# A decoder step on eight cores: the first weights of the forget gate are loaded earlier, and the second half of the queries is computed behind the first forget tile

## The chip, the cores and the metric

The kernel runs on the eight cores of one Trainium2 chip. All eight run the same program on different data: core c has 128 of the 1024 prompt positions as its own, with the positions before them as context, and one of the eight samples. The cores exchange nothing. The metric is device time in microseconds of the slowest core, the median of several executions.

Each core has a TensorE (PE in the rows; PEld is its weight load), a VectorE (DVE), a ScalarE (ACT), a GpSimd (POOL) and a SyncE (SP) that issues the loads. Each engine executes its own list of instructions in order and waits at semaphores.

## The reference

One layer, for a prompt and for a group of samples. Cut to what the change touches:

```python
xn = RMSNorm_pre(x);  z = xn @ w_in
aq, ak, av, ag, bq, bfg, bi, bg, cu, cg, mg = split_in(z)
# branch B (HGRN2), 8 heads with a state of 128x128
f = lb + (1 - lb) * sigmoid(bfg);  kin = 1 - f
S_t = diag(f_t) S_{t-1} + kin_t (x) i_t;   o_t = S_t^T q_t
```

`bq`, `bf` (in the reference `bfg`) and `bi` are three blocks of 1024 columns of one product. `lb` comes from `hgrn_lb_logits`. Branches A (attention) and C (pooling), the gates, the branch projections, the merge and the last projection follow, and none of them is touched.

## The kernel before, in words

**Units and quarters.** A unit is 512 columns of a weight matrix with all 1024 rows; `bq0` and `bq1` are the two units of `bq`, and so on. It is loaded in four quarters of 512 KB (256 rows each). `stream()` (L123) lists the units in the order in which they are loaded; SyncE goes through that list with `load_upto` (L334). A quarter goes into one of `NR` = 8 raw slots in turn, so a load waits until the quarter eight places ahead in the list has been used.

**Light and heavy units.** A light unit (`light_quarter`, L378) is multiplied directly in f32, for the 136 own positions: 64 matrix instructions as the profile counts them, 16 to a quarter. A heavy unit (`bf0`, `bi0`, `bf1`, `bi1`) runs over all 1032 positions as three products of fp32r halves. ScalarE rounds the quarter to its high half (`hi_upto`, L349), and VectorE (odd quarters of `bf0`) or GpSimd (the rest) subtracts to get the low half (`lo_upto`, L360). A tile of a heavy unit is 128 of its columns over three thirds of 344 positions: 72 matrix instructions, three PSUM banks. In the first tile (`first_tile_of`, L400) the thirds run one after the other, and at the first third TensorE waits for the low half of each quarter; in the others (`tile_of`, L413) they are interleaved.

**The first stage** (L487 to L825). The own positions `x_o` (608 KB) come first: ScalarE squares them, TensorE sums the squares with a matrix of ones, and the sum's root gives the norm. Then the 1032 positions come in four chunks of 258 (`x_c`, 1032 KB each). For chunk c ScalarE does `square(c)`, TensorE `squares(c)`, ScalarE `root(c)`, VectorE a reciprocal and eight multiplications (a scale by gain and norm), ScalarE `high(c)` and VectorE `x_low(c)`. The quarters of `bq0` and `bq1` stand between the chunks' sums in TensorE's list. VectorE's `queries(0)` and `queries(1)` take the two units out of PSUM. After all that TensorE runs the first tile of `bf0`.

**Order on ScalarE.** Behind the last `high` ScalarE waits for `xf` (the normed own positions, made by VectorE right behind `queries(1)`, L794 to L796) and for the last quarter of `bq1`, because it writes over the tile which that unit reads. It then makes the fp32r halves of the own positions, one exponential for `lb`, and then `gates(0)` (L684), which reads the three banks of the first `bf0` tile through a sigmoid and frees them. The lines are:

```python
act.wait_ge(xf_ready, 1)                      # L666
steps.wait(act, ("bq1", 3))                   # L667
act.activation(own_hl[:, :, 0, :], ...)       # L668, then L669
act.wait_ge(lb_sub, 1)                        # L672
act.activation(ex[:, :], lg[:, :], ACT.Exp)   # L673, then gates(0)
```

**Banks.** PSUM has 8 banks. `banks.go_round` (L230) gives a ring in which banks are taken in turn; a second ring, where one is given, is for light units alone. `take` (L236) makes TensorE wait until the bank's last reader has freed it. Before, the light ring holds eight entries (2, 3, 4, 5 for `bq0` and 6, 7, 2, 3 for `bq1`), and the ring set behind them is 4, 5, 0, 1, 6, 2, 3: the first `bf0` tile takes 4, 5, 0 and the second 1, 6, 2.

**SyncE's list** (L741 to L753): `x_o`, the gain, chunk 0, one quarter, chunk 1, six small loads of constants, two quarters, chunk 2, one quarter, chunk 3, and then the stream.

Of the kernel before, what the change touches and what calls it, by code (L numbers as in the profile page):

```python
# [17 lines left out]
F32 = mybir.dt.float32  # L18
# [48 lines left out]
KEYS = (2 * P, 5 * OC, CL)  # L67
KEYS_W = 2 * P + 5 * OC + CL
SCRATCH = 1024
SLO = 32  # L70
LONG, LONG_S = 7, 6

# [50 lines left out]
def stream():  # L123


    def cols(at):
        return [("w_in", 2 * q, at) for q in range(4)]

    def half(w, e):
        return [(w, 2 * q, 512 * e) for q in range(2)]  # L130

    def whole(w, e):
        return [(w, 2 * q, 512 * e) for q in range(4)]

    u = [("bq0", cols(COL_BQ)), ("bq1", cols(COL_BQ + 512)),
         ("bf0", cols(COL_BF)), ("bi0", cols(COL_BI)), ("bf1", cols(COL_BF + 512)), ("bi1", cols(COL_BI + 512)),
         ("bg0", cols(COL_BG)), ("bg1", cols(COL_BG + 512)), ("cu", cols(COL_CU)), ("cg", cols(COL_CG)),
         ("ag", cols(COL_AG))]
    for g in (2, 1):
        u += [(f"aq{g}", cols(COL_AQ + GROUP * g)), (f"ak{g}", cols(COL_AK + GROUP * g)),  # L140
              (f"akt{g}", [(f"wk_t{g}", h, 512 * e) for e in range(2) for h in (0, 2)])]
    u += [("aq0", cols(COL_AQ)), ("ak0", cols(COL_AK))]
    u += [(f"av{g}", cols(COL_AV + GROUP * g)) for g in (0, 2, 1)]
    for b, (w, part) in enumerate((("w_br_b", whole), ("w_br_c", half), ("w_br_a", half))):
        for kind, b2, e in MERGE:
            if b2 == b:
                u.append((f"gate{b}{e}", cols(COL_MG + D * (1, 2, 0)[b] + 512 * e)) if kind == "gate" else
                         (f"branch{b}{e}", part(w, e)))

    u += [("out", half("w_out", 0) + half("w_out", 1) + whole("w_out", 0)[2:] + whole("w_out", 1)[2:])]  # L150
    return u
# [10 lines left out]
def build_program(ins, outs):  # L162
# [4 lines left out]
    with ctx:  # L167
        def sb(name, shape, dt=F32, scope=ctx):
            return scope.enter_context(nc.sbuf_tensor(name, list(shape), dt))
# [16 lines left out]
        own_hl = nc.alloc_sbuf_tensor_at("x_own_hi_lo", [P, KO, 2, OWN], F32R, offset=y_at_byte)  # L186
        Y_B, Y_C, Y_A = 0, BH, BH + CG
        xs = sb("x_sample", (P, KO, SLO + TB), F32R)
        ident = sb("ident", (P, P))
        ones = sb("ones", (P, P))  # L190
        eps = sb("eps", (P, 1))
        g_pre = sb("g_pre", (P, KO))
        g_post = sb("g_post", (P, KO))
        lb = sb("lower_bound", (P, BH))
        one_lb = sb("one_minus_lower_bound", (P, BH))
        h_norm = sb("h_norm", (P, 1))
        p_scale = sb("p_scale", (P, CG))
        gate_a = sb("gate_a", (P, AH, NEW))
        gate_c = sb("gate_c", (P, CG, NEW))
        ext = sb("pool_ext", (P, CG, HIST + OWN))  # L200
# [112 lines left out]
        def last(name):  # L313
            return units[name][0] + units[name][1]
# [172 lines left out]
        with ExitStack() as scope:  # L487
            area1 = sb("s1_area1", (P, 2 * KO * CHUNK), F32, scope)
            area2 = sb("s1_area2", (P, 3 * PRE + 1 + 3 * 512), F32, scope)
            rstd = [sb(f"s1_rstd{i}", (P, CHUNK), F32, scope) for i in range(2)]  # L490
            lg = sb("s1_lb", (P, BH), F32, scope)
            ex = sb("s1_lb_exp", (P, BH), F32, scope)

            raw = [area[:, i * KO * CHUNK:(i + 1) * KO * CHUNK] for area in (area1, area2) for i in range(2)]
# [13 lines left out]
            x_ready = sem("s1_x_ready")  # L508
            lb_exp, lb_sub = sem("s1_lb_exp_ready"), sem("s1_lb_sub")
            k_ready = sem("s1_k_decayed")  # L510
            N_CONST = 6

            def part(flat):
                return flat[:, 0:KO * CHUNK].rearrange("p (k n) -> p k n", k=KO)
# [16 lines left out]
                eng.wait_ge(xh_ready, c + 1)  # L531
                eng.tensor_tensor(x_part(1, c), x_raw(c), x_part(0, c).bitcast(F32), ALU.subtract).then_inc(x_ready, 1)

            banks.go_round((0, 1), (2, 3, 4, 5, 6, 7, 2, 3))
            with nc.Block() as block:  # L535
                @block.tensor
                def _(pe):
# [22 lines left out]
                    squares(1)  # L560
                    light_quarter(pe, "bq0", 3, gained)
                    squares(2)
                    light_quarter(pe, "bq1", 0, gained)
                    squares(3)
                    for q in range(1, 4):
                        light_quarter(pe, "bq1", q, gained)
                    banks.go_round((4, 5, 0, 1, 6, 2, 3))

                    def turn(h):

# [24 lines left out]
                    for blk in range(2):  # L595
                        f, v = f"bf{blk}", f"bi{blk}"
                        for m in range(4):
                            h = 4 * blk + m
                            three = [banks.take(pe, ("f", h, b)) for b in range(3)]
                            if h == 0:  # L600
                                first_tile_of(pe, f, [(("f", h, b), three[b][:, 0:THIRD], x_cols(b * THIRD, (b + 1) * THIRD),
                                                       x_parts_in[b]) for b in range(3)])
                            else:
                                tile_of(pe, f, m, [(("f", h, b), three[b][:, 0:THIRD], x_cols(b * THIRD, (b + 1) * THIRD))
                                                   for b in range(3)], m == 3)
                            if m > 0:
                                turn(h - 1)
                        for m in range(VT + 2):
                            bank = banks.take(pe, ("v", blk, m))
                            if m < VT:  # L610
                                rows_of(pe, v, bank[:, :], x_run(P * (m + 1), P * (m + 2)), ("v", blk, m))
                            elif m == VT:
                                pe.wait_ge(own_lo, 1)
                                rows_of(pe, v, bank[:, :], x_own, ("v", blk, m))
                            else:
                                sample_rows_of(pe, v, bank, ("v", blk, m))
                            if m == 0:
                                pe.wait_ge(xs_ready, 1)
                                turn(4 * blk + 3)
                            elif m <= VT:  # L620
                                state_sum(blk, m - 1)

                @block.scalar
                def _(act):
# [17 lines left out]
                    def high(c):  # L642
                        act.wait_ge(xn_ready, c + 1)
                        act.activation(x_part(0, c), x_raw(c), ACT.Copy).then_inc(xh_ready, 1)
# [8 lines left out]
                    root(0)  # L653
                    square(1)
                    root(1)
                    square(2)
                    high(0)
                    root(2)
                    square(3)
                    high(1)  # L660
                    root(3)
                    high(2)
                    hi_upto(act, last("bf0") - 2)
                    high(3)
                    hi_upto(act, last("bf0"))
                    act.wait_ge(xf_ready, 1)  # L666
                    steps.wait(act, ("bq1", 3))  # L667
                    act.activation(own_hl[:, :, 0, :], xf[:, :, HIST:HIST + OWN], ACT.Copy).then_inc(own_hi, 1)  # L668
# [30 lines left out]
                    for blk in range(2):  # L699
                        f, v = f"bf{blk}", f"bi{blk}"  # L700
                        for m in range(4):
                            hi_upto(act, last(f) + (0, 1, 1, 4)[m])
                            gates(4 * blk + m)
                            if m > 0:
                                keys(4 * blk + m - 1)
# [34 lines left out]
                @block.sync  # L740
                def _(sp):  # L741
                    sp.dma_start(xg, A["x_o"]).then_inc(own_in, 16)
                    sp.dma_start(g_pre[:, :], A["norm_pre"]).then_inc(g_in, 16)
                    for c in range(4):
                        sp.dma_start(x_raw(c), A["x_c"][:, :, c * CHUNK:(c + 1) * CHUNK]).then_inc(x_in[c], 16)
                        if c == 1:
                            for dst, src in ((g_post[:, :], A["norm_post"]),
                                             (lg[:, :], A["lb_logits"]), (h_norm[:, :], A["hgrn_norm"]),
                                             (p_scale[:, :], A["pool_scale"]), (ident[:, :], A["ident"]),
                                             (ext_s[:, :, 0:POOL], A["pool_hist"])):  # L750
                                sp.dma_start(dst, src).then_inc(consts_in, 16)
                        load_upto(sp, (1, 3, 4, 4)[c])
                    load_upto(sp, last("bi1") + NR)  # L753

                @block.vector
                def _(dve):
# [22 lines left out]
                    for c in range(4):  # L779
                        banks.freed(dve, ("ssq", c))  # L780
                        ch.link(dve.reciprocal(rstd[c % 2][:, :], rstd[c % 2][:, :]))
                        for k in range(KO):
                            ch.step(dve.scalar_tensor_tensor(out=x_raw(c)[:, k, :], in0=x_raw(c)[:, k, :],
                                                             scalar=g_pre[:, k:k + 1], in1=rstd[c % 2][:, :],
                                                             op0=ALU.mult, op1=ALU.mult))
                        ch.wait()
                        dve.sem_inc(xn_ready, 1)
                        if c:
                            x_low(dve, c - 1)
                        if c == 1:  # L790
                            queries(0)
                    x_low(dve, 3)
                    lo_upto(dve, "dve", last("bf0"))
                    queries(1)  # L794
                    ch.link(dve.tensor_tensor(xf[:, :, :], xg, rstd_o[:, :].unsqueeze(1).broadcast_to([P, KO, XO]), ALU.mult))
                    dve.sem_inc(xf_ready, 1)  # L796
# [1129 lines left out]
```

## Time and profile before

| | |
|---|---|
| median of 3 executions | 679.45 us (678.29 to 681.49) |
| profiled execution | 681.4 us |
| its span on the slowest core (core 0) | 679.9 us |
| spans of the eight cores | 664.1 to 679.9 us |
| PE busy, PEld busy | 614.8 us (90%), 571.7 us (84%) |
| DVE, ACT, POOL busy | 211.6, 165.1, 80.7 us |

The span is the time from the first to the last instruction on a core, so 1.5 us of the profiled execution lie outside it. Busy shares are averages over the whole span; TensorE is nearly always busy except in the first tenth and in some stretches behind the middle. The granted clock of TensorE is given as a share of its full speed: 1.00 is 2.4 GHz and 0.50 is 1.2 GHz.

### The profile page before, as it was taken

The numbers are of one execution on the slowest core, as the hardware profiler recorded it, in microseconds if no ns is written. First come the engines' busy times: TensorE is split into PE (matmuls) and PEld (weight loads), VectorE is DVE, ScalarE is ACT, GpSimd is POOL, SyncE is SP. The second block draws the span as 40 slices with busy tenths as digits, with TensorE's granted clock in tenths as the row PEclk, the third lists the DMA queues.
The fourth block names the chain that finished last, engine by engine and source line by source line (L and its number), as shares of the span: only waits on it lengthen the run. The fifth ranks groups of instructions, "written<-read, shape, count | busy, mean of one in ns | idle before, by whom it ended". The sixth has DMA issues, their size and how long they took to land. (4 is left out here: it accounts for less than half of the span.)

```text
span 679.9 us, 11324 instructions; the slowest of 8 cores (664.1 to 679.9 us)
## 1 busy us (share of the span) xinstructions
PE 614.8 (90%) x4358; PEld 571.7 (84%) x4358; DVE 211.6 (31%) x374; ACT 165.1 (24%) x314; POOL 80.7 (12%) x38
## 2 busy tenths in 40 slices
PE   3793999999999999999998999976679999879994
PEld 3683999887999887899897999974479999879994
DVE  1579426000326000554162122122633141131213
ACT  2352323212113111112322102424742130101002
POOL 0003304101404000000000000312151400000000
PEclk9987999999999999999598999997889899979998
DMA  8985203010313000666099547693680052999920
GB/s 207 238 254 158 73 15 93 1 32 0 94 33 94 1 1 0 173 191 178 39 143 309 152 130 175 197 243 112 163 242 1 9 133 57 299 311 312 309 101 33
DMA packets 53076, 90.14 MB, mean 133 GB/s; under 512 B 5520, under 2 KB 16016, under 8 KB 52896
## 3 DMA queue, kind: packets, MB, share of 16 engines
q1 hardware_dynamic: 53024, 89.42, 46.7%
q8 instruction: 36, 0.59, 0.4%
q14 instruction: 16, 0.13, 0.1%
HBM read 86.07 MB, written 3.34 MB: 132 GB/s over the span
## 5 line engine op out<-in xcount | busy, mean ns | idle before, releaser
L388 PE MATMUL psum<-xf,w_raw 128*128 128x136 f32 (+1 forms) x896 | 109.3, 282 | 3.4 <-PEq L535 2.1
L388 PEld LDWEIGHTS psum<-xf,w_raw 128*128 128x128 f32 x896 | 106.6, 191 | 4.7 <-issue 4.3
L366 POOL TENSOR_TENSOR w_lo<-w_raw,w_hi 128x1024 fp32r<-128x1024 f32 x26 | 68.0, 2626 | 213.1 <-ACT w_hi L357 213.0
L437 PE MATMUL psum<-w_hi,xc 128*128 128x512 f32 x224 | 73.8, 401 | 0.0
L422 PE MATMUL psum<-xc,w_hi 128*128 128x344 f32 x336 | 62.2, 320 | 0.0
L422 PEld LDWEIGHTS psum<-xc,w_hi 128*128 128x128 f32 x336 | 54.4, 188 | 0.2
L437 PEld LDWEIGHTS psum<-w_hi,xc 128*128 128x128 f32 x224 | 42.1, 188 | 9.5
L437 PE MATMUL psum<-w_lo,xc 128*128 128x512 f32 x112 | 44.3, 395 | 0.0
L357 ACT ACTIVATE w_hi<-w_raw 128x1024 fp32r<-128x1024 f32 x32 | 33.1, 1055 | 41.8 <-PE psum L1340 16.2
L1222 PE MATMUL psum<-xc,a_q_keys 128*128 128x256 f32 (+1 forms) x192 | 39.4, 388 | 0.0
L422 PE MATMUL psum<-xc,w_lo 128*128 128x344 f32 x168 | 35.4, 319 | 0.0
L1222 PEld LDWEIGHTS psum<-xc,a_q_keys 128*128 128x128 f32 x192 | 33.6, 208 | 2.0
L388 PE MATMUL psum<-y_branches,w_raw 128*128 128x136 f32 x192 | 27.0, 304 | 8.5 <-DMA w_raw<-in_w_in 8.5
L388 PEld LDWEIGHTS psum<-y_branches,w_raw 128*128 128x128 f32 x192 | 26.0, 211 | 9.9 <-issue 9.7
L455 DVE COPY b_area<-psum 8x512 f32<-8x512 f32 x2 | 1.4, 682 | 100.9 <-PE psum L447 100.9
L1312 PE MATMUL psum<-a_prob_t,a_x_rows 128*128 128x128 f32 x128 | 25.9, 285 | 4.1 <-ACT a_prob_t_sample L1434 4.1
L422 PEld LDWEIGHTS psum<-xc,w_lo 128*128 128x128 f32 x168 | 28.0, 188 | 0.0
L719 ACT ACTIVATE s_area<-psum 128x512 f32<-128x512 f32 x14 | 8.4, 600 | 76.8 <-PE psum L437 76.8
L1340 PE MATMUL psum<-a_x_u,w_hi 128*128 128x272 f32 x128 | 26.5, 307 | 0.0
L1314 PE MATMUL psum<-a_prob_t,a_x_rows 128*128 128x128 f32 x128 | 25.7, 284 | 0.0
L1542 DVE TENSOR_TENSOR a_q_keys<-psum,a_q_keys 128x512 fp32r<-128x512 f32 x16 | 11.1, 692 | 44.4 <-ACT a_q_keys L1390 44.2
L437 PEld LDWEIGHTS psum<-w_lo,xc 128*128 128x128 f32 x112 | 21.1, 189 | 4.4
(254 smaller groups left out, 949.0 us busy)
## 6 DMA issues: line engine op xcount, KB each, us to landing
w_raw<-in_w_in SPq DMA_DIRECT2D x96, 512.0 KB, 7.8
s_area<-in_x_c SPq DMA_DIRECT2D x4, 1032.0 KB, 14.6
w_raw<-in_wk_t SPq DMA_DIRECT2D x8, 512.0 KB, 8.8
a_x_rows<-in_x_r SPq DMA_DIRECT2D x4, 1024.0 KB, 16.2
w_raw_more<-in_w_br_b SPq DMA_DIRECT2D x8, 512.0 KB, 13.4
w_raw_more<-in_w_in SPq DMA_DIRECT2D x8, 512.0 KB, 15.2
w_raw<-in_w_out SPq DMA_DIRECT2D x4, 512.0 KB, 15.6
w_raw_more<-in_w_out SPq DMA_DIRECT2D x4, 512.0 KB, 14.9
```

What stands on the lines that cost most here:

```text
L357: act.activation(w_hi[:, s % NQ, :, :], raw_of(n), ACT.Copy).then_inc(hi_ready, 1)
L366: eng.tensor_tensor(w_lo[:, s, :, :], raw_of(n), w_hi[:, s, :, :].bitcast(F32), ALU.subtract).then_inc(lo_ready[who], 1)
L388: mm = pe.matmul(light_banks[name, m][:, 0:x(k).shape[-1]], raw_of(n)[:, k % 2, m * P:(m + 1) * P], x(k), start=(k == 0), stop=(k == 2 * n ...
L422: mm = pe.matmul(out, w_tile(w, name, k, m), x(k)[:, part, :], start=(k == 0 and w is w_hi and part == 0 and not shared), stop=(k == KO - ...
L437: mm = pe.matmul(out, x(k)[:, part, :], w_row(w, name, k), start=(k == 0 and w is w_hi and part == 0), stop=(k == KO - 1 and part == 1))
L455: ch.link(dve.tensor_copy(dst, bank[SLO:SLO + TB, :]))
L719: banks.free(act.activation(dst, bank[:, :], ACT.Copy), ("v", blk, m))
L1222: mm = pe.matmul(out, q2[(k + KO * (2 - g)) % Q2][:, w, j * P:(j + 1) * P], xc[:, k, part, c:c + CLS * n - CLS + 1:CLS], start=(k == 0 and ...
L1312: pe.matmul(out[:, :, j, :], x_r[:, 2 * j, k * P:(k + 1) * P], pt[g][:, 0, j * P:(j + 1) * P], start=True, stop=False)
L1314: mm = pe.matmul(out[:, :, j, :], x_r[:, 2 * j + 1, k * P:(k + 1) * P], pt[g][:, 1, j * P:(j + 1) * P], start=False, stop=True)
L1340: mm = pe.matmul(own[m][:, 0:2 * NEW].rearrange("p (a n) -> p a n", a=2), w_tile(w, u, k, m), xu[:, k, part, 0:m + 2:m + 1, :], start=(k = ...
L1542: banks.free(dve.tensor_tensor(q2[i % Q2][:, 1, :].rearrange(form, j=CLS, h=AH), bank.rearrange("p (h j i) -> p h j i", h=AH, j=CLS), q2[i ...
```

## The change

It has five parts. (1) In `stream()` the unit `bf0` goes ahead of `bq1`; SyncE issues its four quarters right behind the fourth chunk of positions. (2) TensorE runs `bq1` behind the first tile of `bf0` instead of ahead of it; the rings become 2, 3, 4, 5 for `bq0` and 6, 0, 1, 2, 3, 4, 5 behind that, with no second ring. (3) In ScalarE's list each `high` goes one place ahead, and two of `bf0`'s four roundings go ahead of `high(2)`; in VectorE's list the low halves of `bf0` go ahead of `x_low(3)`. (4) The gains, the logits, two scales and the identity are one tensor, loaded in two pieces: the small ones as the second load of all, the identity behind `bf0`, with the pooling history. (5) `x_c` is laid out so that each chunk is contiguous in a partition.

```diff
-    u = [("bq0", cols(COL_BQ)), ("bq1", cols(COL_BQ + 512)),
-         ("bf0", cols(COL_BF)), ("bi0", cols(COL_BI)), ("bf1", cols(COL_BF + 512)), ("bi1", cols(COL_BI + 512)),
+    u = [("bq0", cols(COL_BQ)), ("bf0", cols(COL_BF)), ("bq1", cols(COL_BQ + 512)), ("bi0", cols(COL_BI)), ("bf1", cols(COL_BF + 512)), ("bi1", cols(COL_BI + 512)),
...
-        ident = sb("ident", (P, P))
+        packed = sb("packed", (P, SMALL + P))
+        ident = packed[:, SMALL:SMALL + P]
...
-        g_pre = sb("g_pre", (P, KO))
-        g_post = sb("g_post", (P, KO))
+        g_pre, g_post, lg = (packed[:, KO * i:KO * (i + 1)] for i in range(3))
...
-            N_CONST = 6
+            N_CONST = 2
...
-            banks.go_round((0, 1), (2, 3, 4, 5, 6, 7, 2, 3))
+            banks.go_round((0, 1), (2, 3, 4, 5))
...
                     squares(2)
-                    light_quarter(pe, "bq1", 0, gained)
                     squares(3)
-                    for q in range(1, 4):
-                        light_quarter(pe, "bq1", q, gained)
-                    banks.go_round((4, 5, 0, 1, 6, 2, 3))
+                    banks.go_round((6, 0, 1, 2, 3, 4, 5))
...
                                 first_tile_of(pe, f, [(("f", h, b), three[b][:, 0:THIRD], x_cols(b * THIRD, (b + 1) * THIRD),
                                                        x_parts_in[b]) for b in range(3)])
+                                light(pe, "bq1", gained)
...
                     root(1)
+                    high(0)
                     square(2)
-                    high(0)
                     root(2)
+                    high(1)
                     square(3)
-                    high(1)
                     root(3)
+                    hi_upto(act, first("bf0") + 2)
                     high(2)
-                    hi_upto(act, last("bf0") - 2)
+                    hi_upto(act, last("bf0"))
                     high(3)
-                    hi_upto(act, last("bf0"))
...
-                    sp.dma_start(g_pre[:, :], A["norm_pre"]).then_inc(g_in, 16)
+                    sp.dma_start(packed[:, 0:SMALL], A["packed"][:, 0:SMALL]).then_inc(g_in, 16)
                     for c in range(4):
-                        sp.dma_start(x_raw(c), A["x_c"][:, :, c * CHUNK:(c + 1) * CHUNK]).then_inc(x_in[c], 16)
-                        if c == 1:
-                            for dst, src in ((g_post[:, :], A["norm_post"]),
-                                             (lg[:, :], A["lb_logits"]), (h_norm[:, :], A["hgrn_norm"]),
-                                             (p_scale[:, :], A["pool_scale"]), (ident[:, :], A["ident"]),
-                                             (ext_s[:, :, 0:POOL], A["pool_hist"])):
-                                sp.dma_start(dst, src).then_inc(consts_in, 16)
-                        load_upto(sp, (1, 3, 4, 4)[c])
+                        sp.dma_start(x_raw(c), A["x_c"][c, :, :, :]).then_inc(x_in[c], 16)
+                        load_upto(sp, (1, 3, 4, 8)[c])
+                    sp.dma_start(ident[:, :], A["packed"][:, SMALL:]).then_inc(consts_in, 16)
+                    sp.dma_start(ext_s[:, :, 0:POOL], A["pool_hist"]).then_inc(consts_in, 16)
                     load_upto(sp, last("bi1") + NR)
...
+                    lo_upto(dve, "dve", last("bf0"))
                     x_low(dve, 3)
-                    lo_upto(dve, "dve", last("bf0"))
                     queries(1)
```

## Rows read from the trace of the kernel before

**Rows 1.** Spans and mean granted clocks by core, the slowest core's line.
```profile
core 0: 679.9 us, clock 0.944
```

**Rows 2.** Waits of TensorE, whole span: engine, line, releaser; us in total, times, longest.
```profile
PE psum L409 <- DVE w_lo L366: 10.0, 1, 10.0
```

**Rows 3.** Windows: length, busy us (instructions) of each engine, PE clock, DMA share, GB/s.
```profile
10.00:20.00 10.00, 6.44 (x32) 5.95 (x31) 1.10 (x1) 2.31 (x2) 0.00 (x0) 0.83 0.98 242
...
64.40:68.00 3.60, 3.59 (x13) 3.60 (x14) 3.41 (x10) 0.00 (x0) 0.00 (x0) 0.50 0.67 177
68.00:76.70 8.70, 8.70 (x56) 8.70 (x56) 1.40 (x6) 5.18 (x9) 2.67 (x2) 0.98 0.33 109
...
77.00:330.00 253.00, 250.61 (x1736) 226.66 (x1734) 71.31 (x90) 52.59 (x132) 36.70 (x15) 0.99 0.22 62
```

**Rows 4.** Timeline of TensorE: start us, us, instruction, [idle before it <- releaser].
```profile
6.72 4.05 PE L552 MATMUL psum<-b_area,ones 128*128 128x152 f32 x16 [6.72 <-ACT b_area L649]
14.34 3.45 PE L388 MATMUL psum<-y_branches,w_raw 128*128 128x136 f32 x16 [3.56 <-DMA w_raw<-in_w_in]
17.63 3.65 PE L544 MATMUL psum<-b_area,ones 128*128 128x258 f32 x16
21.16 4.08 PE L388 MATMUL psum<-y_branches,w_raw 128*128 128x136 f32 x32
...
32.73 3.96 PE L388 MATMUL psum<-y_branches,w_raw 128*128 128x136 f32 x16 [4.01 <-DMA w_raw<-in_w_in]
...
47.07 5.72 PE L388 MATMUL psum<-y_branches,w_raw 128*128 128x136 f32 x48
...
64.41 0.91 PE L409 MATMUL psum<-xc,w_hi 128*128 128x344 f32 x2 [9.96 <-DVE w_lo L366]
...
76.68 1.12 PE L422 MATMUL psum<-xc,w_hi 128*128 128x344 f32 x6
```

**Rows 5.** Timeline of SyncE: the first of the six loads of constants.
```profile
4.33 5.25 SPq L751 DMA_DIRECT2D g_post<-in_norm_post  x1
```

**Rows 6.** Timeline of ScalarE in the chunks' part of the stage.
```profile
21.38 0.48 ACT L639 ACTIVATE s_rstd<-psum,eps 128x258 f32<-128x258 f32 x1 [6.67 <-PE psum L544]
...
31.15 1.92 ACT L633 ACTIVATE b_area<-s_area 128x2064 f32<-128x2064 f32 x1 [1.85 <-DMA s_area<-in_x_c]
...
47.76 1.92 ACT L644 ACTIVATE xc<-s_area 128x2064 fp32r<-128x2064 f32 x1
```

**Rows 7.** Timeline of VectorE in the chunks' part of the stage.
```profile
43.30 3.27 DVE L783 SCALAR_TENSOR_TENSOR s_area<-s_area,g_pre,s_rstd 128x258 f32<-128x258 f32 x8
...
49.06 1.76 DVE L781 RECIPROCAL s_rstd<-s_rstd 128x258 f32<-128x258 f32 x1
50.92 5.27 DVE L783 SCALAR_TENSOR_TENSOR s_area<-s_area,g_pre,s_rstd 128x258 f32<-128x258 f32 x8
56.45 4.53 DVE L532 TENSOR_TENSOR xc<-s_area,xc 128x2064 fp32r<-128x2064 f32 x2 [0.26 <-DVE s_area L783]
```

**Rows 8.** Line L366 on VectorE, 50 to 70 us: duration ns min/median/max, first and last start.
```profile
L366 DVE TENSOR_TENSOR w_lo<-w_raw,w_hi x2: 1212/2286/3361, 60.9 to 64.2; 128x1024 fp32r<-128x1024 f32 x2
```

**Rows 9.** Timeline of GpSimd: its first low half.
```profile
50.77 2.36 POOL L366 TENSOR_TENSOR w_lo<-w_raw,w_hi 128x1024 fp32r<-128x1024 f32 x1 [50.07 <-ACT w_hi L357]
```

**Rows 10.** Timeline of VectorE and ScalarE from the last query to the gates.
```profile
66.14 0.27 DVE L773 TENSOR_TENSOR b_area<-psum,s_rstd_own 128x128 f32<-128x128 f32 x1
...
68.07 1.06 ACT L668 ACTIVATE x_own_hi_lo<-xf 128x1024 fp32r<-128x1024 f32 x1 [7.86 <-DVEq L796]
...
70.97 1.28 ACT L688 ACT_TABLE_LOAD   x1
72.27 0.18 ACT L688 ACTIVATE b_area<-psum 128x8 f32<-128x8 f32 x1
...
72.50 0.35 ACT L695 ACTIVATE s_area<-psum 128x208 f32<-128x208 f32 x1
73.14 0.46 ACT L695 ACTIVATE s_area<-psum 128x344 f32<-128x344 f32 x1 [0.28 <-PE psum L409]
```

More of the change, by code:

```diff
@@ L69 @@
 SCRATCH = 1024
+SMALL = 3 * KO + CG + 1
 SLO = 32
@@ L188, in build_program @@
         xs = sb("x_sample", (P, KO, SLO + TB), F32R)
-        ident = sb("ident", (P, P))
+        packed = sb("packed", (P, SMALL + P))
+        ident = packed[:, SMALL:SMALL + P]
         ones = sb("ones", (P, P))
         eps = sb("eps", (P, 1))
-        g_pre = sb("g_pre", (P, KO))
-        g_post = sb("g_post", (P, KO))
+        g_pre, g_post, lg = (packed[:, KO * i:KO * (i + 1)] for i in range(3))
         lb = sb("lower_bound", (P, BH))
         one_lb = sb("one_minus_lower_bound", (P, BH))
-        h_norm = sb("h_norm", (P, 1))
-        p_scale = sb("p_scale", (P, CG))
+        p_scale, h_norm = packed[:, 3 * KO:3 * KO + CG], packed[:, 3 * KO + CG:SMALL]
         gate_a = sb("gate_a", (P, AH, NEW))
@@ L490, in build_program @@
             rstd = [sb(f"s1_rstd{i}", (P, CHUNK), F32, scope) for i in range(2)]
-            lg = sb("s1_lb", (P, BH), F32, scope)
             ex = sb("s1_lb_exp", (P, BH), F32, scope)
@@ L701, in _ @@
                         for m in range(4):
-                            hi_upto(act, last(f) + (0, 1, 1, 4)[m])
+                            hi_upto(act, first(v) + (0, 1, 1, 4)[m])
                             gates(4 * blk + m)
@@ L1865 @@
     same = {"w_in": x["w_in"][0], "w_br_a": x["w_br_a"][0], "w_br_b": x["w_br_b"][0], "w_br_c": x["w_br_c"][0],
-            "w_out": x["w_out"][0], "norm_pre": feat(x["norm_pre"][0]), "norm_post": feat(x["norm_post"][0]),
-            "lb_logits": feat(x["hgrn_lb_logits"][0]), "hgrn_norm": feat(x["hgrn_norm"][0]),
-            "pool_scale": feat(x["pool_scale"][0]), "pool_w": np.ascontiguousarray(x["pool_w"][0].transpose(1, 0, 2)),
-            "ident": c["ident"], "level": c["level"], "s_mask": c["s_mask"]}
+            "w_out": x["w_out"][0], "packed": np.concatenate([feat(x["norm_pre"][0]), feat(x["norm_post"][0]), feat(x["hgrn_lb_logits"][0]),
+                                      feat(x["pool_scale"][0]), feat(x["hgrn_norm"][0]), c["ident"]], axis=1), "pool_w": np.ascontiguousarray(x["pool_w"][0].transpose(1, 0, 2)),
+            "level": c["level"], "s_mask": c["s_mask"]}
     for g in (1, 2):
@@ L1882 @@
                      "x_o": tiles(np.concatenate([seq[PRE - HIST:], x["x_sample"][core]])),
-                     "x_c": tiles(np.concatenate([x["x_sample"][core], seq[::-1]])),
+                     "x_c": np.ascontiguousarray(tiles(np.concatenate([x["x_sample"][core], seq[::-1]]))
+                                                 .reshape(P, KO, 4, CHUNK).transpose(2, 0, 1, 3)),
                      "x_r": np.ascontiguousarray(back.transpose(1, 2, 0, 3).reshape(P, 2 * CLS, D)),
```

## The prediction

> **What bounds the kernel now.** I read the spans of the cores first: core 0 ends last, with 679.9 us [rows 1]. The profiled execution took 681.4 us, so 1.5 us lie outside the span, and it stands 1.95 us above the median of 679.45. I make the sum as a difference on this execution and put it on the median.
>
> Then the windows. From 77 to 330 us TensorE is busy for 250.6 of 253 us at a granted clock of 0.99 [rows 3]. So whatever moves the start of the second `bf0` tile moves everything behind it by the same amount; that start is at 76.68 us [rows 4], and it is the mark for the sum. Ahead of it, the longest wait of TensorE in the whole span is for VectorE's low half of a `bf0` quarter, 10.0 us [rows 2]; it ends at 64.41, and from there the first tile runs without a gap until 76.68, 12.27 us [rows 4]. The start is therefore set by a chain over TensorE, ScalarE and VectorE for four chunks, and not by one engine.
>
> **The start of the first tile (parts 1, 3, 4, 5).** The first sum of squares is untouched, and TensorE is free of it at 6.72 + 4.05 = 10.77. The first `bq0` quarter starts at 14.34, because its load was late [rows 4]. Ahead of it in the queue are the own positions and one chunk. The chunk and the quarter, 1.58 MB, would take 6.5 us at the 242 GB/s of the stretch in which chunks move [rows 3]. From about 5 us on, when the own positions are in (they are squared and summed by 6.72), this gives 11.5. The bounds are 10.8 (load hidden) and 14.3 (as now). I take 11.5, since the bytes ahead of it stay the same.
>
> From there, with handovers of 0.1 us (the sum ends at 17.63 + 3.65 = 21.28, the root starts at 21.38 [rows 4, 6]):
> - TensorE: quarter, sum, two quarters, sum: 2.04 + 3.65 + 4.08 + 3.65 = 13.4 us. These are full-clock lengths; the quarter is half of the row with two [rows 4].
> - ScalarE then has `root(1)`, `high(0)`, `square(2)` in its new order: 0.48 + 1.92 + 1.92 + handovers = 4.5 us [rows 6], in which the fourth quarter hides. TensorE sums: 3.65. Once more 4.5 for `root(2)`, `high(1)`, `square(3)`, and 3.65.
> - So `root(3)` starts 29.8 us behind the first quarter: 41.3. Before each of these two sums TensorE idles a few us. After an idle stretch of 4.01 us a quarter took 3.96 instead of 2.04 [rows 4], so I add 0.7 for a lower clock: 42.0. The bounds are 10.8 + 29.8 = 40.6 and 14.3 + 29.8 + 1.9 = 46.0.
>
> Later loads don't bind: the own positions, the chunks, `bq0` and `bf0` are 9.0 MB, at 242 GB/s 37 us, so all have landed by about 40, ahead of the first rounding at 42.5.
>
> From `root(3)` to the low half that TensorE waits for, VectorE does a reciprocal (1.76), the scale (3.27), one `x_low` (half of 4.53) and the first low half (1.21), with 0.58 for the root and 0.6 for gaps [rows 6 to 8]: 9.6 us. The change takes `x_low(3)` out of this stretch, and an `x_low(1)` that stood ahead of the reciprocal. Against GpSimd it costs more: the fourth chunk's scale took 5.27 against the third's 3.27, while GpSimd made its low half from 50.77 to 53.13 [rows 7, 9], and the first of VectorE's two low halves took 3.36 against 1.21 [rows 8]. That is 4.15 us together. GpSimd's two low halves still fall into this stretch, as ScalarE rounds their quarters right behind `root(3)` and `high(2)`. I take the 4.15, and the bound is 0. So 42.0 + 13.8 = 55.8 for the main run of the first tile, between 40.6 + 9.6 = 50.2 and 46.0 + 13.8 = 59.8. Against 64.41 that is **8.6 us gained** (4.6 to 14.2). The first tile then takes the same 12.3 us; `x_low(3)` ends 1.2 + 2.3 us behind the first low half, and the last third needs it only some 9 us into the tile.
>
> **`bq1` behind the first tile (part 2).** The same 64 instructions, now on the path. 48 of them take 5.72 us [rows 4], so 64 take **7.6 us lost**. Before, they lay in the wait for VectorE, which would have been there anyway. TensorE has nothing to put into the shortened wait.
>
> **A new wait at the second tile.** The ring is 6, 0, 1, 2, 3, 4, 5. The first tile takes 6, 0, 1, `bq1` takes 2, 3, 4, 5 (no ring of its own any more), so the second tile needs 6, 0, 1 again, all three, and TensorE waits for `gates(0)`. Before, it took 1, 6, 2, none of them the first tile's. `gates(0)` is queued on ScalarE behind L666 to L673: `xf`, which VectorE makes behind `queries(1)`, which now needs the end of `bq1`. In the trace of before the chain ran without a wait from the last query at 66.14 to the first bank's release at 72.50 + 0.35 = 72.85; two more reads of 0.46 follow, overlapped by some 0.1: 73.6 [rows 10]. So 7.5 us, and 0.2 for the two handovers, **7.7 us lost**, with nothing behind the waiting take on TensorE that could run (it executes in order: the second tile, then the transposes). Bounds 7.2 and 8.2, for the handovers and what of the queries already runs beside the last quarter.
>
> ScalarE: the activation tables are in this chain. The Trainium skill ("ScalarE: Activation LUTs", section "What ACT_TABLE_LOAD costs") gives 1283 ns for a load and 1380 ns of drain on top. In the trace the load of 1.28 us is followed by its sigmoid after 0.02 us [rows 10]. Two switches by the page would make the estimate of this wait 2.8 us longer, 10.5; the trace shows no drain, so the sum stays with the rows.
>
> **The clock behind the wait.** TensorE restarts after 10 us of idling at 0.50, and 13 instructions took 3.60 us; at 0.98 56 took 8.70, 0.155 each, so 13 would take 2.0 [rows 3]. The 7.7 us of the new wait should cost the same **1.6 us** at the second tile (0 to 1.9); the cost at the first tile is there in both.
>
> **Parts at nothing.** SyncE stood for 5.25 us at the first of the six constants [rows 5], and the loads behind it were late by that; this is in the 8.6 through the earlier quarter and chunks, which after the change have landed when they are asked for. The identity and history are needed at the first transposes, tens of us after they land. `bf1`'s loads now wait for `bq1`, but are needed a whole `bi0` later; `bi0`'s follow the low halves as before. The ring is shifted alike for everything behind the second tile.
>
> **The sum**: -8.6 + 7.6 + 7.7 + 1.6 = +8.3 us. The profiled execution would be 689.7; on the median, 679.45 + 8.3 = **687.8 us**. All low bounds give -14.2 + 7.6 + 7.2 + 0 = +0.6 (680.1), all high ones -4.6 + 7.6 + 8.2 + 1.9 = +13.1 (692.6).
>
> **Rivals.**
> 1. The other side: loads are the real limit of the start. If the first stage follows them, the fewer and larger pieces pull everything forward. The point from which it decides is a main run before 64.41 - 16.9 = 47.5: from there the change isn't slower. With 45.5 the time is 677.4. For it: TensorE waited for loads twice, 3.56 and 4.01 us [rows 4], and SyncE 5.25 [rows 5]. Against it: those three together don't make 16.9, and even the all-low chain, without any waiting for loads, ends at 50.2. [...] Chance 0.10.
> 2. The wait at the second tile isn't exposed: the gates are read in time. Then -8.6 + 7.6 = -1.0: 678.4, no change that can be told. For it: nothing in the profile, as the three banks were never taken twice in a row; against it the order of ScalarE's list. Chance 0.08.
> 3. The start hardly moves, as clock and loads stay as they are (4.6 us): 691.8. For it: clock 0.83 in the stretch where TensorE first works [rows 3]. Chance 0.06.
> 4. The wait is longer than its parts, by the table drain or more: 690.6. Chance 0.04.
>
> **The numbers.** The forecast of a slower kernel, near 687.8, has 0.72. An effect within 0.5% (3.4 us) is about what a measurement can't tell from none. Faster by more: half of rival 1 and a little of rival 2, 0.07. The same: the rest of both and the low end of the forecast, 0.16. Slower: 0.77. The range is 680 to 692.5: the bounds of the sum, which leave out rival 1 and most of rival 2.
>
> **What would show it.** In the profile after: the main run of the first tile at 50 to 60 us; 64 instructions of `bq1` behind it in 7.6 us; then a wait of TensorE of 7 to 8 us at the second tile, released by ScalarE's read of the first tile (L695), with the granted clock at 0.50 behind it; the second tile starting near 83 instead of 76.68; the windows behind it shifted by that and otherwise alike. The prediction is wrong if the main run starts before 48, if TensorE goes from `bq1` into the second tile without a gap, or if a later stage gives the delay back.

## The result: slower, by twice what was forecast

The changed kernel takes 696.71 us (median of 4, 693.20 to 697.15) against 678.87 us (median of 4, 675.89 to 681.49). The ratio is 1.0255, with a 95% interval of 1.0223 to 1.0287, so it costs 17.3 us (15.1 to 19.5). The forecast was 687.8 us, 8.3 over the median of 679.45 that was known then, with a range up to 692.5: the sign was right, the size half of what came. The two profiled executions, 681.49 us before and 696.34 after, lie 14.9 us apart.

The profile after is of core 2, which ends last; this execution took 696.34 us. TensorE's timeline of it, where [rows 4] stood before (start us, us, instruction, [idle before it <- releaser]):

```profile
6.87 4.16 PE L550 MATMUL psum<-b_area,ones 128*128 128x152 f32 x16 [6.87 <-ACT b_area L645]
12.62 2.09 PE L387 MATMUL psum<-y_branches,w_raw 128*128 128x136 f32 x16 [1.59 <-DMA w_raw<-in_w_in]
...
31.04 5.41 PE L542 MATMUL psum<-b_area,ones 128*128 128x258 f32 x16 [2.57 <-ACT b_area L629]
40.95 5.41 PE L542 MATMUL psum<-b_area,ones 128*128 128x258 f32 x16 [4.51 <-ACT b_area L629]
...
59.46 0.91 PE L408 MATMUL psum<-xc,w_hi 128*128 128x344 f32 x2 [7.68 <-DVE w_lo L365]
...
72.58 7.58 PE L387 MATMUL psum<-y_branches,w_raw 128*128 128x136 f32 x64
87.83 2.06 PE L421 MATMUL psum<-xc,w_hi 128*128 128x344 f32 x6 [7.68 <-ACT s_area L691]
...
101.38 0.93 PE L571 MATMUL psum<-packed,s_area 128*128 128x128 f32 x7
```

Read it from the bottom. The second `bf0` tile starts at 87.83; on core 0 before it was 76.68. Ahead of it stand a wait of 7.68 us, ended by ScalarE's read of the first tile, and `bq1` with 7.58 us. Both are the new terms of the forecast, nearly to the tenth. But the main run of the first tile starts at 59.46, and not at 55.8. In the two sums of the third and fourth chunk, 5.41 us each instead of 3.65, lies most of that on this core.

The clock in these stretches (length, busy us and instructions of PE, PEld, DVE, ACT, POOL, granted clock, DMA share, GB/s), beside [rows 3]:

```profile
31.00:46.40 15.40, 10.81 (x32) 8.22 (x32) 12.14 (x23) 4.10 (x3) 0.00 (x0) 0.78 0.58 188
...
72.50:80.20 7.70, 7.66 (x66) 7.45 (x64) 1.09 (x6) 0.00 (x0) 0.00 (x0) 1.00 0.44 120
87.80:91.50 3.70, 3.67 (x13) 3.70 (x14) 3.49 (x3) 0.82 (x1) 2.73 (x1) 0.50 0.00 0
...
88.00:330.00 242.00, 239.62 (x1637) 216.34 (x1638) 67.75 (x85) 44.65 (x106) 35.36 (x14) 0.98 0.23 60
```

The second tile begins at 0.50, 13 instructions in 3.67 us, just as the first tile did before. From 88 us on TensorE is as full as it was from 77 (239.6 of 242 us against 250.6 of 253), so the delay is carried along.

The new wait ends on ScalarE, whose timeline answers to [rows 10]:

```profile
82.21 1.06 ACT L664 ACTIVATE x_own_hi_lo<-xf 128x1024 fp32r<-128x1024 f32 x1 [24.48 <-DVEq L788]
...
85.11 1.28 ACT L684 ACT_TABLE_LOAD   x1
86.41 0.18 ACT L684 ACTIVATE b_area<-psum 128x8 f32<-128x8 f32 x1
86.48 0.27 ACT L686 ACTIVATE b_area<-psum 128x128 f32<-128x128 f32 x1
86.64 1.05 ACT L691 ACTIVATE s_area<-psum 128x208 f32<-128x208 f32 x3
```

ScalarE idles 24.48 us for `xf`, which VectorE can make only behind `bq1`; the three banks are free at 86.64 + 1.05 = 87.69, and TensorE starts at 87.83.

### The profile page after: what moved, and what is told of

Its sections match the earlier page's. It is cut to its first block and busy times, and to the rows that moved or that the text cites. A ratio compares the mean times of both kernels' runs of the same rounds, so it can differ in the third digit from the quotient of the medians.

```text
span 694.8 us, 11320 instructions; the slowest of 8 cores (683.1 to 694.8 us)
## 1 busy us (share of the span) xinstructions
PE 621.7 (89%) x4358; PEld 576.8 (83%) x4358; DVE 211.3 (30%) x374; ACT 164.5 (24%) x314; POOL 79.1 (11%) x38
## 5 line engine op out<-in xcount | busy, mean ns | idle before, releaser
L387 PE MATMUL psum<-xf,w_raw 128*128 128x136 f32 (+1 forms) x896 | 111.2, 285 | 3.3 <-PEq L533 2.1
L387 PEld LDWEIGHTS psum<-xf,w_raw 128*128 128x128 f32 x896 | 108.6, 194 | 4.6 <-issue 4.2
L365 POOL TENSOR_TENSOR w_lo<-w_raw,w_hi 128x1024 fp32r<-128x1024 f32 x26 | 66.5, 2571 | 206.2 <-ACT w_hi L356 205.9
L421 PE MATMUL psum<-xc,w_hi 128*128 128x344 f32 x336 | 64.0, 327 | 7.7 <-ACT s_area L691 7.7
L421 PEld LDWEIGHTS psum<-xc,w_hi 128*128 128x128 f32 x336 | 55.9, 193 | 8.0 <-issue 7.9
L436 PEld LDWEIGHTS psum<-w_hi,xc 128*128 128x128 f32 x224 | 42.1, 188 | 9.5
L356 ACT ACTIVATE w_hi<-w_raw 128x1024 fp32r<-128x1024 f32 x32 | 33.1, 1056 | 42.1 <-PE psum L1332 17.8
L387 PE MATMUL psum<-y_branches,w_raw 128*128 128x136 f32 x192 | 23.4, 280 | 2.5 <-DMA w_raw<-in_w_in 2.5
L387 PEld LDWEIGHTS psum<-y_branches,w_raw 128*128 128x128 f32 x192 | 22.7, 190 | 3.3 <-issue 3.3
L1534 DVE TENSOR_TENSOR a_q_keys<-psum,a_q_keys 128x512 fp32r<-128x512 f32 x16 | 11.1, 691 | 44.9 <-ACT a_q_keys L1382 44.7
## 6 DMA issues: line engine op xcount, KB each, us to landing
a_x_rows<-in_x_r SPq DMA_DIRECT2D x4, 1024.0 KB, 16.6
w_raw_more<-in_w_out SPq DMA_DIRECT2D x4, 512.0 KB, 11.4
```

Of the source, the lines that this page charges most:

```text
L356: act.activation(w_hi[:, s % NQ, :, :], raw_of(n), ACT.Copy).then_inc(hi_ready, 1)
L365: eng.tensor_tensor(w_lo[:, s, :, :], raw_of(n), w_hi[:, s, :, :].bitcast(F32), ALU.subtract).then_inc(lo_ready[who], 1)
L387: mm = pe.matmul(light_banks[name, m][:, 0:x(k).shape[-1]], raw_of(n)[:, k % 2, m * P:(m + 1) * P], x(k), start=(k == 0), stop=(k == 2 * n ...
L421: mm = pe.matmul(out, w_tile(w, name, k, m), x(k)[:, part, :], start=(k == 0 and w is w_hi and part == 0 and not shared), stop=(k == KO - ...
L436: mm = pe.matmul(out, x(k)[:, part, :], w_row(w, name, k), start=(k == 0 and w is w_hi and part == 0), stop=(k == KO - 1 and part == 1))
L1534: banks.free(dve.tensor_tensor(q2[i % Q2][:, 1, :].rearrange(form, j=CLS, h=AH), bank.rearrange("p (h j i) -> p h j i", h=AH, j=CLS), q2[i ...
```

## The experiments

Since cores and executions scatter by some us in the early part, the table gives means over the eight cores: the start of the fourth root, of the main run of the first tile (behind the wait for VectorE's low half), and of the second tile, each read from the core's timeline. The ratios are to the kernel before on the same chip. The runs themselves lie on three chips (the four from the own ring to the filled gaps on one; the move alone, the loads alone and the first two versions at the end on a second; the second profile and the last version on a third), so a start is compared across chips, and a ratio never is.

| kernel | 4th root | main run | second tile | ratio (95%) |
|---|---|---|---|---|
| before | 45.7 | 62.8 | 75.2 | 1 |
| before, a second profile | 44.0 | 61.4 | 73.9 | |
| changed | 46.8 | 59.7 | 88.1 | 1.0255 (1.0223 to 1.0287) |
| own ring for `bq1` | 47.1 | 60.0 | 80.6 | 1.0169 (1.0130 to 1.0209) |
| `bq1` in front | 46.3 | 59.3 | 72.4 | 0.9987 (0.9966 to 1.0008) |
| squares first | 42.2 | 56.1 | 84.0 | 1.0185 (1.0147 to 1.0223) |
| idle gaps filled | 42.7 | 55.7 | 81.5 | 1.0131 (1.0098 to 1.0165) |
| before + move alone | 44.7 | 62.0 | 89.9 | 1.0274 (1.0245 to 1.0302) |
| before + loads alone | 42.1 | 59.9 | 72.7 | 0.9998 (0.9975 to 1.0020) |

The theory was: the move of `bq1` is the whole loss, by its own time, by the bank wait and by the clock behind that wait; the rest of the change gains little, because the new order on ScalarE leaves TensorE idle and then slow. The rivals: ScalarE's late gates cost it whatever the banks, or the loss sits in the loads and lists.

**One part undone: `bq1` in front again.**

```diff
                     squares(3)
+                    light(pe, "bq1", gained)
-                    banks.go_round((6, 0, 1, 2, 3, 4, 5))
+                    banks.go_round((4, 5, 0, 1, 6, 2, 3))
...
-                                light(pe, "bq1", gained)
```

(The first ring is 2, 3, 4, 5, 6, 7, 2, 3 again.)

> The changed kernel, but bq1 is computed ahead of the first bf0 tile again (rings as before the change); loads, packing, layout and the new orders of ScalarE and VectorE stay. Theory (moving bq1 is the whole loss, and the rest of the change gains about 3 us at the start): the first tile's main run starts at 59 to 60 us as in the changed kernel, the second tile at about 72 instead of 88, and the time is 675 to 679, 2 to 4 us under before. Rival (bq1 in front delays the first tile, or the loss sits in the loads and orders): the main run starts 4 us or more later and the time is 684 us or more.

Measured: 0.9987 (0.9966 to 1.0008). The main run stays where it was, at 59.3, and the second tile comes at 72.4. TensorE's timeline on its core 1:

```profile
45.41 7.58 PE L387 MATMUL psum<-y_branches,w_raw 128*128 128x136 f32 x64
...
58.71 0.91 PE L408 MATMUL psum<-xc,w_hi 128*128 128x344 f32 x2 [4.78 <-DVE w_lo L365]
...
71.98 1.12 PE L421 MATMUL psum<-xc,w_hi 128*128 128x344 f32 x6
```

The same 7.58 us of `bq1` stand here in the wait for VectorE, which is 4.78 us long even so, and nothing waits behind the tile. So undoing the move takes away the whole loss. What all other parts are worth together is 0.9 us (a loss of 0.5 to a gain of 2.3), under the 2 to 4 that I expected.

**One part alone: the move on the kernel before.** TensorE's list and the rings as in the change; loads, constants, layout and the other lists as before.

> The kernel before with part 2 alone: bq1 computed behind the first bf0 tile, rings 2, 3, 4, 5 and 6, 0, 1, 2, 3, 4, 5; order of loads, constants, layout and the lists of ScalarE and VectorE as before. Theory (the move costs bq1's 7.6 us, a wait of 7.7 and 2.2 of lower clock, less the 2 to 3 us by which the fourth sum comes earlier): 14 to 16 us over before. Rival (the loss needs the new loads or lists): within 6 us of before.

Measured: 1.0274, which is 18.6 us (16.6 to 20.5) at the 677.46 of its comparison, somewhat more than the 14 to 16 expected: the expectation took off 2 to 3 us for an earlier fourth sum, and the main run, at 62.0, came no such time earlier. The waits of TensorE in its first 110 us (line, releaser: us in total, times, longest):

```profile
PE psum L409 <- DVE w_lo L366: 9.1, 1, 9.1
PE psum L422 <- ACT s_area L693: 7.7, 1, 7.7
```

The same wait of 7.7 us at the second tile, without any of the new loads or orders. With the run above this settles it from both sides: the move alone makes the loss, and without the move there is none.

**The ring.**

```diff
-                    banks.go_round((6, 0, 1, 2, 3, 4, 5))
+                    banks.go_round((6, 0, 1, 2, 3, 4, 5), (2, 3, 4, 5))
```

> The changed kernel, but bq1 has its own ring of banks 2, 3, 4, 5, so that the second bf0 tile takes 2, 3, 4 (freed by the queries) and not the first tile's 6, 0, 1. Theory (the wait at the second tile is the ring's): TensorE's 7.7 us wait at the second tile falls to under 1 us and the clock stays at 1.00 there, which is worth 7.7 - 0.7 + 2.2 = 9.2 us; some of it may come back at the first transposes, since the gates are read no earlier: about 688 to 690 us against 696.7. Rival (the wait is ScalarE's late gates, whatever the banks): the wait only moves to the transposes behind the second tile and the time stays within 3 us of 696.7.

Measured: 1.0169, so 0.86% or 5.8 us are back, of 9.2 less what returns. Its waits of TensorE:

```profile
PE psum L571 <- DVE s_area L812: 2.2, 1, 2.2
...
PE psum L421 <- DVE b_area L767: 0.2, 1, 0.2
```

The wait at the second tile falls from 7.7 to 0.2, and 2.2 us come back at the first transposes (L571), which wait for the decayed keys: the gates are as late as ever, and the second tile covers all but this. Both theories hold a part; the ring's is the larger. What stays, 11.4 us over before, is for the most part `bq1` on the path (7.6) and those 2.2.

**The order on ScalarE.**

```diff
-                    high(0)
                     square(2)
+                    high(0)
                     root(2)
-                    high(1)
                     square(3)
+                    high(1)
```

> The changed kernel, but ScalarE does each square ahead of the high of the chunk two before again. Theory (the new order of ScalarE makes TensorE idle before the third and fourth sums, and they then run at the lower clock, 5.41 us each instead of 3.65): both sums take 3.65 us, the fourth root starts 5 to 7 us earlier than 46.5 us, VectorE then becomes the limit, and the first tile's main run starts about 3 us earlier (56 to 57): 692 to 694 us. Rival (VectorE's queue sets the start in any order): the main run stays at 59 to 60 and the time at 696 to 697.

Measured: 1.0185, 0.7% or 4.7 us better than the changed kernel, where 3 were expected. The two sums on its core 1:

```profile
30.32 3.73 PE L542 MATMUL psum<-b_area,ones 128*128 128x258 f32 x16 [0.79 <-ACT b_area L629]
36.74 5.41 PE L542 MATMUL psum<-b_area,ones 128*128 128x258 f32 x16 [2.70 <-ACT b_area L629]
```

The idle stretches ahead of them shrink from 2.57 and 4.51 us to 0.79 and 2.70. Only the first of the two sums is back at full clock, against the expectation (the second is on one core of the eight); the fourth root still comes 4.6 us earlier on the mean of the cores.

**The clock alone.** Products of ones into a bank that nothing reads, 8 and 16 ahead of the two sums, 16 and 28 ahead of the first tile and of its main run, 28 ahead of the second tile:

```diff
+        def warm(pe, n):
+            for _ in range(n):
+                pe.matmul(psum[:, 7, 0:P], ones[:, :], ones[:, :], start=True, stop=True)
...
+                    warm(pe, 8)
                     squares(2)
+                    warm(pe, 16)
                     squares(3)
+                    warm(pe, 16)
...
+                                warm(pe, 28)
```

> The changed kernel with idle gaps of TensorE filled by products of ones into a bank that nothing reads (8 ahead of the third sum, 16 ahead of the fourth, 16 ahead of the first tile, 28 ahead of its third product group, 28 ahead of the second tile); everything else as it is. Theory (the lower clock behind the gaps costs about 3.3 us in the sums, 1.9 at the first tile, 2.2 at the second): the granted clock stays at 1.00 in the first 100 us and the time falls by 6 to 7.5 us, to about 690. Rival (the clock costs nothing on the path, the chain waits for the other engines): within 2 us of 696.7.

Measured: 1.0131, 1.24% or 8.4 us better than the changed kernel, a little over the 6 to 7.5 expected. Its sums on core 2, and the granted clock of its first 100 us:

```profile
32.02 3.73 PE L549 MATMUL psum<-b_area,ones 128*128 128x258 f32 x16 [0.81 <-ACT b_area L640]
40.26 3.73 PE L549 MATMUL psum<-b_area,ones 128*128 128x258 f32 x16 [0.94 <-ACT b_area L640]
```

```profile
0.00:100.00 100.00, 85.34 (x583) 82.51 (x584) 53.25 (x79) 32.02 (x38) 11.65 (x9) 0.98 0.52 161
```

At a mean clock of 0.98 (0.85 in the changed kernel on its core 2) both sums take 3.73 us, as on all eight cores; with ScalarE's new order unchanged, the fourth root starts at 42.7, near the 42.0 of the forecast, which had put only 0.7 us for the clock. No work was removed, so the lower clock by itself costs the changed kernel about this much. By the means over the cores it is 2.5 us in the two sums, 2.6 in the first tile (10.5 instead of 13.1) and 2.2 at the second, 7.3 together; the kernel before, whose first tile takes 12.4, pays part of it too.

**The loads alone.** The kernel before with packed constants and positions by chunk.

> The kernel before with parts 4 and 5 of the change alone (constants packed, identity loaded behind the stream's first eight quarters, positions contiguous by chunk); order of units, rings and the lists of TensorE, ScalarE and VectorE as before. Theory (loads cost the start a few us, through the sums of the third and fourth chunk that wait for them): the three waits of TensorE for quarters, 8.5 us, nearly go, the fourth root starts near 42 instead of 45.7, the main run near 59 instead of 62.8; 3 to 4 us under before. Rival (the loads are hidden by the engines' chain): main run at 62 or later, within 1 us of before.

Measured: 0.9998 (0.9975 to 1.0020). Its waits of TensorE on core 7:

```profile
PE psum L408 <- DVE w_lo L365: 10.0, 1, 10.0
...
PE psum L387 <- DMA w_raw<-in_w_in: 2.8, 1, 2.8
```

The wait for quarters is 2.8 us, where the kernel before had 7.0 on its core 7 and 8.5 on its core 0, and on this chip the main run starts at 59.9, near the 59 expected; but the time does not move. The expectation of 3 to 4 us missed. The next run tells why in part.

**Before, a second time.**

> The kernel before once more, unchanged, for a second profile of its start. Theory (the execution that the prediction was worked out from was a late one, 681.4 us against medians of 676 to 679): main run of the first tile at 59.5 to 61.5 on the mean of the cores instead of 62.8, second tile at 72.5 to 74 instead of 75.2, so that the changed kernel's start (59.7) gained next to nothing. Rival (the start is the same in each execution): 62.8 and 75.2 again within 0.5 us, and the gain of 3 us is given back somewhere behind the start.

Measured: 61.4 and 73.9 instead of 62.8 and 75.2, in an execution of 674.96 us. The starts scatter by execution and by core (58.6 to 63.4 and 61.2 to 64.7 for the main run in the two profiles), and the one that the prediction read was the later of these two, and the slowest of its four. The second is of another chip, so execution and chip are not told apart here. Against this second profile the loads alone bring the main run forward by 1.5 us, which is within what the ratio can hide.

**Versions meant to beat both.** `bq1` in front, squares first, and VectorE's two low halves ahead of `x_low(2)`:

```diff
+                        if c == 3:
+                            lo_upto(dve, "dve", last("bf0"))
                         if c:
                             x_low(dve, c - 1)
...
-                    lo_upto(dve, "dve", last("bf0"))
                     x_low(dve, 3)
```

> The changed kernel with three edits: bq1 is computed ahead of the first bf0 tile again, ScalarE squares ahead of high again, and VectorE makes its two low halves of bf0 ahead of x_low(2). Theory (the start is set by the chain root(3), reciprocal, scale, low half; bq1 fits into TensorE's wait for it): fourth root near 42, main run of the first tile near 53 instead of 62.8 on the mean of the cores before, second tile near 65.5; 9 to 10 us under before, 666 to 668 where before is 676. Rival (bq1 in front, or the third chunk's low half, delays the tile now that the start is early): main run at 56 or later, 671 or more.

Measured: 0.9902 (0.9868 to 0.9935), main run at 54.1, second tile at 66.5. It beats both kernels, by 6.6 us on the one before; 9 to 10 were expected. With the units in the old order, on the kernel with the loads alone:

```diff
+                    hi_upto(act, first("bf0") + 2)
                     high(2)
-                    hi_upto(act, last("bf0") - 2)
+                    hi_upto(act, last("bf0"))
                     high(3)
-                    hi_upto(act, last("bf0"))
```

(VectorE's list as in the diff above.)

> The kernel before with parts 4 and 5 and, of part 3, two roundings of bf0 ahead of high(2), and with VectorE's two low halves of bf0 ahead of x_low(2); bf0 stays behind bq1 in the stream and in TensorE's list. Theory (the order of the units is not needed, the loads and the earlier low halves are): main run of the first tile at 52 to 54, second tile near 65; 9 to 10 us under before, as the run with bf0 first in the stream. Rival (bf0's loads come too late behind bq1's): ScalarE's first rounding waits for a load, the main run comes 3 us or more later than in the run with bf0 first.

Measured: 0.9924 (0.9899 to 0.9949), main run at 54.5, second tile at 66.9. That is 5.1 us under the kernel before, not the 9 to 10 expected. So the early load of `bf0` is not needed for the gain; the intervals overlap. Last, on the first of the two, the low halves still earlier:

```diff
-                        if c == 3:
+                        if c == 2:
                             lo_upto(dve, "dve", last("bf0"))
...
                     high(1)
+                    hi_upto(act, first("bf0") + 2)
                     root(3)
-                    hi_upto(act, first("bf0") + 2)
-                    high(2)
                     hi_upto(act, last("bf0"))
+                    high(2)
                     high(3)
```

> The run with bq1 in front, squares first and low halves ahead of x_low(2), and two further moves: ScalarE rounds two of bf0's quarters ahead of root(3) and the other two right behind it (ahead of high(2)), and VectorE makes its two low halves right behind the third chunk's scale. Theory (the start is VectorE's and ScalarE's queue, not the loads, which have landed by about 37 us): the first tile's first third runs right behind bq1 near 49 without the wait for a low half (now 4.9 us), the last third waits for x_low(3) near 57, the second tile starts 4 to 5 us earlier, near 62: ratio 0.982 to 0.987 to before. Rival (the wait only moves to x_low(2) and x_low(3), as VectorE has the same work): second tile not before 65, ratio 0.989 to 0.992.

Measured: 0.9907 (0.9861 to 0.9954), second tile at 68.7, where the theory had 62 and the rival 65 or later: the rival. VectorE and GpSimd on its core 3:

```profile
41.11 7.49 DVE L775 SCALAR_TENSOR_TENSOR s_area<-s_area,packed,s_rstd 128x258 f32<-128x258 f32 x8
48.86 2.36 DVE L365 TENSOR_TENSOR w_lo<-w_raw,w_hi 128x1024 fp32r<-128x1024 f32 x2 [0.27 <-DVE s_area L775]
```

```profile
41.57 5.15 POOL L365 TENSOR_TENSOR w_lo<-w_raw,w_hi 128x1024 fp32r<-128x1024 f32 x2 [40.88 <-ACT w_hi L356]
```

The scale takes 7.49 us instead of 3.27, just while GpSimd makes its two low halves, and everything behind it on VectorE slips by that. The longest of the eight operations of the scale took 2.59 us, the median 0.48; the difference is about one GpSimd half (2.36). The Trainium skill ("SBUF — State Buffer", section "SBUF: two separate sides") says that when a VectorE operation with two SBUF inputs meets a GpSimd one that reads SBUF, their shared port pair is locked for a whole instruction and the other fully blocks. The rows agree: 4.2 us of the 5.15 are lost to the scale. Moving these halves moves the block to another operation: in the first of the three versions, on its core 3, an `x_low` took 4.25 us instead of 2.31.

## Why the prediction was wrong in size

- **`bq1` on the path**, 7.6 forecast, 7.58 measured: right.
- **The wait at the second tile**, 7.7 forecast, 7.7 on all eight cores: right, place and releaser too. The drain that the Trainium skill adds to a table load ("ScalarE: Activation LUTs", section "What ACT_TABLE_LOAD costs") is not in it: the trace has a load of 1.28 us at 85.11 and the sigmoid at 86.41, 0.02 us behind it.
- **The clock behind the wait**, 1.6 forecast. From the second tile's start to the first transposes it is 101.38 - 87.83 = 13.55 us on core 2, and on the mean of the cores 13.5 against 11.3 before. So 2.2 measured, over the bound of 1.9.
- **The start of the first tile**, 8.6 us gained forecast (4.6 to 14.2): this step failed. By the run with `bq1` in front, all parts but the move are worth 0.9 us, with at most 2.3; by the profiles' means the main run came 1.6 to 3.1 us earlier, and the tile itself, put at the same 12.3, took 13.1 (12.4 before, 12.6 in the second profile). Two things were mis-sized in this term.
  - First, the fourth root was put at 42.0, at the latest 46.0, and came at 46.8 on the mean (45.0 to 47.9). Of these 4.8 us, 2.2 are the load of the first quarter: it was put at 11.5 and came at 13.7 (14.9 before). The lower clock is the larger part, 3.6 us where 0.7 was put. The two sums took 4.33 and 5.63 us on the mean instead of 3.73 each, which is 2.5; the first quarter and the sum behind it, after the wait for that load, took 1.1 more than at full clock. The bound allowed for one slow row (1.9). I had the row that shows the price (a quarter of 3.96 us behind an idle stretch of 4.01) and took 0.7 from it, though my own timing of ScalarE's new order left TensorE idle twice.
  - The chain itself was right: with the gaps filled, on the six cores whose first quarter ran at full clock, the root came 29.3 us behind that quarter, where 29.8 was put. So was the stretch from the root to the main run, forecast at 13.8, which took 59.46 - 46.51 = 12.95; but GpSimd's part of it, put at 2.0 in the scale and 2.15 in the low half, came as 3.4 in the scale (6.64 instead of 3.27) and none in the low half.
  - Second, the 64.41 that the gain was counted from is one core, core 0, of one execution: the eight cores have 62.8 on the mean in that profile and 61.4 in the other. The core that ends last is not the one that starts last (before, core 4 begins its second tile at 77.54 and core 0 at 76.68; after, core 3 at 89.34 and core 2 at 87.83), so the mean was the row to take.
- **What follows from the two**: with 0.9 gained and 7.6 + 7.7 + 2.2 lost the sum is 16.6 us, against 17.3 measured (15.1 to 19.5).
- **"A later stage gives it back"**: no. The second tile moved by 12.9 us (14.2 against the second profile) and the clock took 2.2 behind it; the time moved by 17.3, so nothing was given back that the interval could show.
- **Rivals.** The loads as the real limit fell with the run of the loads alone. The wait that isn't exposed fell with the trace, and the one longer than its parts with the 7.7. The third, a start that hardly moves, is what happened; it had been given 0.06 and 691.8, with the gain at its bound of 4.6, and it was lower still.

What stays open: why the faster versions gain 5 to 7 us where their second tile comes 7 to 9 us earlier than before. The scatter of the starts between executions and chips would account for 1 to 2 us of it, but that was not measured apart. Nor was it run whether ScalarE can read the first tile's banks ahead of its wait for `xf`, for which it idled 24.48 us.

## What to carry to other kernels

Work that fills a wait costs nothing where it is; moved behind the wait it costs its full time, however short the wait has become. Before moving a unit in TensorE's list, write out the bank ring for the next two tiles and the reader's queue: a bank that comes round one tile earlier waits for everything that its reader's engine has in front of the read. Where a new order leaves TensorE idle, put the lower clock behind each such stretch into the sum, at the price of a row that shows it. And estimate a start from the mean over cores and, where it can be had, over executions, not from the core that ended last.

## What the hardware showed that was not expected

The lower clock behind short gaps cost nearly as much as behind the long one. On core 2, idle stretches of 2.57 and 4.51 us made the two sums 5.41 us long instead of 3.73 each, 3.4 us together (2.5 on the mean of the cores), on a chain that nothing covers; the wait of 7.68 cost 2.2. Filling these and the other gaps of the start with useless products brought 8.4 us, nearly half of the size of the loss, while TensorE did more work.

The length of the gap alone does not decide it. In the changed kernel the third sum took 3.73 us behind 2.60 us of idling on four cores, and 5.14 behind the same 2.60 on a fifth; behind some 4.5 us the fourth sum took 5.41 or more on all eight. The rows do not tell what makes the difference.

```profile
31.93 3.73 PE L542 MATMUL psum<-b_area,ones 128*128 128x258 f32 x16 [2.60 <-ACT b_area L629]
40.16 5.41 PE L542 MATMUL psum<-b_area,ones 128*128 128x258 f32 x16 [4.50 <-ACT b_area L629]
```

These are the two sums of the run with `bq1` in front, on core 1.
